# Second attention of the two layers: heads paired on row halves, full transposes, scores into two banks at a time

## The chip, the cores and the metric

One core of one Trainium2 chip runs the whole kernel as one program. TensorE (PE; PEld is its weight load), VectorE (DVE), ScalarE (ACT), GpSimd (POOL) and SyncE (SP) each run their own list of instructions in order and meet at semaphores. The metric is the device time of one execution in microseconds.

## The reference

Two blocks in float32 on 256 tokens of 1024 channels. The first block has two layers; each adds to x a gated sum of three mixers (latent attention MLA, a convolution, and the second attention, NSA) and then a feed-forward part. The second block, one layer with other attention, a recurrent mixer and a large expert lookup, isn't touched by the change. In NSA 8 query heads of 64 share 2 groups of keys and values, so that heads 0 to 3 use group 0 and heads 4 to 7 group 1:

```python
q = rope(rms_norm(q_raw.reshape(B, S, H, dh), g_q), pos, NSA_ROPE_DIM)      # H = 8 heads, dh = 64
k_cmp = rope(rms_norm(compress(kc, ...), g_k), cmp_pos, NSA_ROPE_DIM)       # 15 blocks, G = 2 groups
s_c = einsum('bqghd,bcgd->bghqc', qb, k_cmp) * scale                        # block scores, softmax, o_c
s_s = einsum('bqghd,bgqnkd->bghqnk', qb, k_sel) * scale                     # selected blocks, o_s
s_w = einsum('bqghd,bkgd->bghqk', qb, k_w) * scale                          # window, o_w
o = einsum('bshnd,bshn->bshd', stack([o_c, o_s, o_w]), sigmoid(gate_logits))
return o.reshape(B, S, H * dh) @ w_o
```

With 256 tokens there are only 4 blocks and the window spans all, so both the selected and the window attention are plain causal attention over 256 keys, with other keys and values each.

## The kernel before, in words

Everything of a layer stays in one SBUF tensor, `mem`; weights come through three slots (SP loads an item when PE has started the one two items earlier). PSUM's eight banks are two rings of four: PE fills a bank of the ACT ring or of the DVE ring, and ACT or DVE empties it. `open_` on PE waits until the bank is free, `take` on the other engine until it is full. Banks are used in one fixed order per ring; `sections` and `ACT_LAYERS` count them so that the second block starts at bank 0.

The order of all work is written out by hand, one function per engine: `layers_pe`, `layers_act`, `layers_v`. Around the change PE runs, per layer:

- the MLA scores, a gate chunk (`chunk_pair`, 16 matmuls of 128 rows by 256 columns), `kvcmp` (the compressed keys and values);
- `nkT` and `qnT`: transposes of the normed keys (2 sets by 2 groups) and queries (8 heads), 64 columns each, which leave everything on partitions 0 to 63; a gate chunk; the one transpose `kcmpT`; the transposes of the MLA probabilities (`probs_transposes`); a gate chunk;
- `Scmp`: block scores of 8 heads by 2 token tiles, 16 matmuls that stream 15 columns, into one bank; the MLA outputs (`outputs`, on column halves, 64 output columns each); a gate chunk;
- `scores(l, 1)`, called S1: for each head one bank with 128 and 256 columns; a gate chunk; transposes of the block probabilities and of the S1 probabilities; a gate chunk; `PVcmp`; outputs; two chunks of the MLA output projection (`mix`);
- `scores(l, 2)`, called S2; two more `mix` chunks; gate chunks, and so on to the merge of the three mixers.

DVE, in its own order: maxima of the MLA scores, probabilities, the compressed keys' norm and rope (`head_norm`, which waits for a square root from ACT), taps 0 to 14 of two chunks of the convolution, softmax of `Scmp`, taps 15 to 21, maxima of S1 (`score_maxima`, two reductions a head, then the bank is free), probabilities (`probabilities`: 1/sum, times the gate, times the exponentials), the remaining taps, and the outputs. ACT copies transposes out of the ACT ring, does the exponentials, and the tanh of the gates.

Of the kernel before, what the change touches and what calls it, by code (L numbers as in the profile page):

```python
# [48 lines left out]
ACT_LAYERS = 184  # L49
SECTIONS_ACT = sections(("layers", 1, ACT_LAYERS), ("attention", 1, 120))  # L50
SECTIONS_DVE = sections(("layers", 1, LAYERS * 64), ("attention", 1, 36))
# [124 lines left out]

def pack_weights1(a, l):
    w = a["w_in"][l]
    u = C_U
    c1 = [a[n][l].reshape(32, 64, P).transpose(1, 0, 2).reshape(64, -1) for n in ("w_cmp_k1", "w_cmp_v1")]  # L180
    gates = [[km(w[:, C_GM + m * D + h * 512:C_GM + m * D + (h + 1) * 512]) for h in range(2)] for m in range(3)]
    parts = [km(w[:, C_CQ:C_CKV]), km(w[:, C_CKV:C_U]), km(w[:, u + 512:u + 1024]), km(w[:, u:u + 512]),
             km(a["w_uq"][l]), km(a["w_ukv"][l]), km(w[:, C_KVN + 512:C_GM]),
             km(w[:, C_QN:C_KVN]), km(w[:, C_KVN:C_KVN + 512][:, KV_ORDER]),
             gates[0][0], np.concatenate(c1, 0), gates[0][1], gates[2][0], gates[2][1], km(a["w_o_mla"][l]),
             gates[1][0], gates[1][1], km(a["w_o_nsa"][l]), km(a["w_conv_out"][l])]
# [139 lines left out]
def build_program(nc, W1, V1, K1, W2_all, VV2, K2, R2, PU, PV, xin, cin, out):  # L326
# [75 lines left out]
    kc = sb(64)  # L402
# [9 lines left out]
    nkT = sb(1024, r2).rearrange("p (s g t) -> p s g t", s=2, g=NG)  # L412
# [91 lines left out]
    def layers_pe(pe):  # L504
# [62 lines left out]

        def probs_transposes(l, r):
# [30 lines left out]
        for l in range(LAYERS):  # L599
# [66 lines left out]
            mm(b[0:30, 0:64], hid[:, 120:150], V["k2"], True, True)  # L666
            for g in range(NG):
                for j in range(4):
                    last = mm(b[32 * j:32 * j + NCMP, 64 + 64 * g:128 + 64 * g],
# [10 lines left out]
            transposes(act_ring, l, "kcmpT", [kc[0:30, :]], 64)  # L680
# [13 lines left out]
            nsa_k = lambda r: lambda h: nkT[:, r - 1, h // 4, :]  # L694
            nsa_v = lambda r: lambda h, t: kvn[:, t, 384 + 256 * (r - 1) + 64 * (h // 4):384 + 256 * (r - 1) + 64 * (h // 4) + 64]
            pe.wait_ge(*qkT_ready.at(l, 1))
            scores(l, 1, lambda h: qnT[:, h, :], nsa_k(1), 64)
# [19 lines left out]
            scores(l, 2, lambda h: qnT[:, h, :], nsa_k(2), 64)  # L717
# [70 lines left out]
        assert len(act_ring.filled["layers"]) == ACT_LAYERS and len(dve_ring.filled["layers"]) == 64 * LAYERS  # L788


    def layers_act(act):
# [47 lines left out]
        for l in range(LAYERS):  # L839
# [70 lines left out]
            for s in range(2):  # L910
                copy_bank(l, "nkT", nkT[0:64, s, :, :], lambda b: b[0:64, :].rearrange("p (g t) -> p g t", g=NG))
            for h in range(0, 8, 2):
                copy_bank(l, "qnT", qnT[0:64, h:h + 2, :], lambda b: b[0:64, :].rearrange("p (h t) -> p h t", h=2))
            act.drain().then_inc(qkT_ready.sem, 1)
            head_roots(l, 4, 30, 1, 64)
            half_tanh(l, 0, 6)
            act.drain().then_inc(merge_gate_ready.sem, 1)
            copy_bank(l, "kcmpT", kcmpT[0:64, :], lambda b: b[0:64, 0:30])
# [57 lines left out]
    def layers_v(v):  # L976
# [86 lines left out]
        def probabilities(l, r):  # L1063
            for half in range(2):
# [4 lines left out]
                if r:  # L1069
                    g = gates.rearrange("p (t h n) -> p h t n", t=TT, h=NH)[:, hs, :, r]  # L1070
                    v.tensor_tensor(scl[:, hs, :], scl[:, hs, :], g, ALU.mult)
# [23 lines left out]
        for l in range(LAYERS):  # L1095
# [62 lines left out]
            v.tensor_copy(kc[0:30, :], b[0:30, 0:64])  # L1158
            for g in range(NG):
                for j in range(4):  # L1160
                    last = v.tensor_copy(vbd[32 * j:32 * j + NCMP, 2 * g + j // 2, (j % 2) * 64:(j % 2) * 64 + 64],
                                         b[32 * j:32 * j + NCMP, 64 + 64 * g:128 + 64 * g])
            last.then_inc(dve_ring.free, 1)
            v.drain().then_inc(vcmp_ready.sem, 1)
            head_norm(l, 4, kc[0:30, :].unsqueeze(1), V["g_k_nsa"])
            rope(kc[0:30, :].unsqueeze(1).unsqueeze(1), C["ccos"][0:30, :].unsqueeze(1),
                 C["csin"][0:30, :].unsqueeze(1)).then_inc(heads_ready.sem, 1)
            convolve((2, 3), range(0, 15))
            b = dve_ring.take(v, "Scmp").rearrange("p (t h n) -> p t h n", t=TT, h=NH)[:, :, :, 0:NCMP]
            v.tensor_tensor(scmp, b, bc(C["cmpmask"].rearrange("p (t n) -> p t n", t=TT), 2, NH), ALU.add).then_inc(dve_ring.free, 1)  # L1170
# [25 lines left out]
            for g in range(NG):  # L1196
                b = dve_ring.take(v, "PVcmp")
                v.tensor_copy(oTn[:, 2 * g:2 * g + 2, :], b.rearrange("p (c t) -> p c t", c=2)).then_inc(dve_ring.free, 1)
# [66 lines left out]
            v.sem_inc(layer_done.sem, 1)  # L1265
        dve_ring.check("layers")
# [1787 lines left out]
```

## Time and profile before

| | us |
|---|---|
| median of 3 runs | 2807.86 |
| lowest, highest | 2803.78, 2813.61 |
| span of the profiled execution (no other time of it is given) | 2812.3 |
| PE busy | 2580.8 |
| DVE busy | 1318.6 |
| ACT busy | 616.5 |

Times in a trace count from the span's start. A row of a stretch gives, for each engine, busy time and instructions; PEclk is the share of full clock that was granted to PE. In a timeline the brackets give the idle time before an instruction and who ended it. One fp32 matmul leaves two records, a transpose one. The first layer's second attention runs from about 153 to 256 us; the second layer repeats it 538 us later.

### The profile page before, as it was taken

To read this page: it belongs to the slowest core of one execution; us is meant where nothing else is said; L and a number is where in the kernel's file an instruction comes from. 1 tells how busy PE (TensorE), PEld (TensorE's weight loads), DVE (VectorE), ACT (ScalarE), POOL (GpSimd) and SP (SyncE) were. 2 spreads that over 40 slices of the span, in tenths; PEclk is the share of its full clock that TensorE was granted. 3 is DMA by queue.
4 is the path that set the end of the run, shared out by engine and by line. 5 is a ranking of instruction groups with operands and counts; after the bars stand their busy time and mean duration, and the time that the engine had idled before them with its cause. 6 is when DMAs were issued, how large, how long until landed. Compare 5 with 4: busy or idle time off the path is not lost.

```text
span 2812.3 us, 52389 instructions
## 1 busy us (share of the span) xinstructions
PE 2580.8 (92%) x22508; PEld 1798.1 (64%) x22508; DVE 1318.6 (47%) x2893; ACT 616.5 (22%) x1334; POOL 508.9 (18%) x402
## 2 busy tenths in 40 slices
PE   8999999999999999998999888889998987778777
PEld 6688685477887844444888887888876533333333
DVE  2873300147631102066375445444416677777765
ACT  2243000014320100115123544433002111111111
POOL 0000000000000000000004344332001554544452
PEclk9999999999999998999999999989999999989999
DMA  5423344343233446215310000001436999999997
GB/s 197 154 91 120 137 157 156 133 168 120 91 127 143 153 157 269 95 60 210 120 60 1 2 3 2 2 2 36 159 144 272 407 416 421 421 421 421 421 421 320
DMA packets 55653, 507.08 MB, mean 180 GB/s; under 512 B 6192, under 2 KB 6192, under 8 KB 7856
## 3 DMA queue, kind: packets, MB, share of 16 engines
q0 software_dynamic: 37056, 269.12, 23.2%
q1 hardware_dynamic: 18416, 235.41, 21.6%
q8 instruction: 129, 2.11, 0.3%
q14 instruction: 52, 0.43, 0.0%
HBM read 503.46 MB, written 1.05 MB: 179 GB/s over the span
## 4 chain that ended last, share of the span: by engine, by line
PE 70%; DVE 11%; DMA 10%; issue 2%; DVEq 2%; ACT 2%; PEld 2%; POOL 0%; ACTq 0%; PEldq 0%; SPq 0%; POOLq 0%
PE psum L518 34%; PE psum L1546 27%; DMA mem<-weights,mem 10%; PE psum L1997 4%; DVE mem L2881 4%; DVE mem L2374 2%; PE psum L745 2%; PEld psum L1546 2%; PE psum L534 1%; PE psum L1969 1%; DVEq L2495 1%; PE psum L1556 1%; DVE mem L2511 0%; DMA mem<-weights 0%; DVE mem L2547 0%
## 5 line engine op out<-in xcount | busy, mean ns | idle before, releaser
L1546 PE MATMUL psum<-mem 64*64 64x64 f32 (+5 forms) x16480 | 961.0, 263 | 75.1 <-DVEq L2661 21.2
L518 PE MATMUL psum<-mem 128*128 128x256 f32 (+9 forms) x4228 | 972.3, 400 | 4.2 <-ACTq L802 2.1
L1546 PEld LDWEIGHTS psum<-mem 64*64 64x64 f32 (+3 forms) x16480 | 778.3, 151 | 257.2 <-issue 150.5
L518 PEld LDWEIGHTS psum<-mem 128*128 128x128 f32 (+4 forms) x4228 | 710.3, 184 | 258.5 <-issue 170.1
L1997 PE MATMUL psum<-mem 128*128 128x512 f32 x1024 | 496.8, 643 | 123.3 <-ACT mem L2338 123.2
L1997 PEld LDWEIGHTS psum<-mem 128*128 128x128 f32 x1024 | 205.7, 206 | 408.0 <-issue 240.1
L3020 POOL DMA_INDIRECT mem<-weights,mem x256 | 317.2, 1239 | 530.2 <-PE psum L1997 266.6
L2881 DVE CUSTOM_DVE_ANT_0 mem<-mem 128x1024 f32<-128x1024 f32 x256 | 307.4, 1224 | 138.0 <-DMA mem<-weights,mem 131.6
L2931 POOL TENSOR_TENSOR mem<-mem 128x512 f32<-128x512 f32 (+2 forms) x132 | 186.4, 1431 | 674.4 <-PE psum L1546 497.0
L2374 DVE TENSOR_TENSOR mem<-psum,mem 128x512 f32<-128x512 f32 (+1 forms) x225 | 151.3, 683 | 286.2 <-PE psum L1546 258.9
L2374 DVE TENSOR_TENSOR mem<-mem 128x4 f32<-128x4 f32 (+7 forms) x219 | 148.3, 685 | 90.0 <-ACTq L2105 67.5
L2333 ACT ACTIVATE mem<-mem 128x4 f32<-128x4 f32 (+2 forms) x70 | 14.3, 205 | 512.3 <-DVE mem L2885 512.3
L1258 DVE TENSOR_TENSOR mem<-mem 128x512 f32<-128x512 f32 x32 | 22.1, 692 | 193.7 <-ACTq L960 193.7
L1049 DVE SCALAR_TENSOR_TENSOR mem<-mem 128x256 f32<-128x256 f32 x240 | 105.7, 481 | 9.0 <-issue 0.4
L1261 DVE TENSOR_TENSOR mem<-psum,mem 128x512 f32<-128x512 f32 x8 | 5.5, 692 | 205.5 <-PE psum L518 205.5
L1274 POOL DMA_DIRECT2D mem<-vectors x1 | 0.5, 538 | 549.3 <-DVEq L1265 549.3
L1276 POOL MEMSET mem<- 128x256 f32 x1 | 0.3, 311 | 503.6 <-ACT mem L963 503.6
L2338 ACT ACTIVATE mem<-mem 128x128 f32<-128x128 f32 x256 | 82.5, 390 | 33.0 <-DVE mem L2374 32.6
L814 ACT ACTIVATE mem<-psum 128x512 f32<-128x512 f32 (+5 forms) x94 | 48.5, 569 | 108.6 <-PE psum L518 104.6
L959 ACT ACTIVATE mem<-psum 128x512 f32<-128x512 f32 x32 | 19.1, 597 | 201.6 <-PE psum L518 201.6
L2237 ACT ACTIVATE mem<-psum 128x512 f32<-128x512 f32 x64 | 38.2, 598 | 111.5 <-PE psum L1546 108.2
L745 PE MATMUL psum<-mem 128*128 128x512 f32 x128 | 59.2, 623 | 3.8 <-DVEq L1247 3.8
(241 smaller groups left out, 1298.6 us busy)
## 6 DMA issues: line engine op xcount, KB each, us to landing
mem<-weights SPq DMA_DIRECT2D x100, 2048.0 KB, 7.3
mem<-weights SPq DMA_DIRECT2D x7, 1024.0 KB, 4.7
mem<-weights SPq DMA_DIRECT2D x2, 2176.0 KB, 8.1
mem<-weights,mem POOLq DMA_INDIRECT x256, 26.5
mem<-weights SPq DMA_DIRECT2D x2, 1536.0 KB, 8.0
mem<-weights SPq DMA_DIRECT2D x2, 1152.0 KB, 8.7
mem<-weights SPq DMA_DIRECT2D x2, 1120.0 KB, 4.9
mem<-x SPq DMA_DIRECT2D x2, 512.0 KB, 5.1
```

Source lines behind the costliest of these rows:

```text
L518: ins = pe.matmul(out, lhsT, rhs, start=start, stop=stop, skip_group_check=skip)
L745: ins = pe.matmul(b, mg[:, k, t * P:(t + 1) * P], w[half][:, k, :], start=k == 0, stop=k == 7)
L814: return A(dst, src(b) if src else b, func).then_inc(act_ring.free, 1)
L1049: v.scalar_tensor_tensor(cacc[:, c, :], src, w, cacc[:, c, :], ALU.mult, ALU.add)
L1546: ins = pe.matmul(out, lhsT, rhs, start=start, stop=stop, skip_group_check=skip)
L1997: last = pe.matmul(psum[:, 4 + 2 * t + half, :], diag[:, n % DIAGS, :], rows_uv[buf_of[n]][:, D + half * 512:D + (half + 1) * 512], start= ...
L2237: A(Dm[:, d * 512:(d + 1) * 512], banks[2 * d], ACT.Copy)
L2338: A(diag[:, n % DIAGS, :], ident, ACT.Copy, scale=g1[:, n:n + 1]).then_inc(diag_ready.sem, 1)
L2374: return v.tensor_tensor(o, a, b, op)
L2881: v.tensor_tensor_reduce(u, u, h2[:, t, :], 1.0, 0.0, ALU.mult, ALU.add, actp[:, n:n + 1])
L2931: return pool.tensor_tensor(o, a, b, op)
L3020: pool.indirect_dma_start(out=rows_uv[buf_of[n]], out_offset=None, in_=UV, in_offset=bass.IndirectOffsetOnAxis(ap=eidx_u[:, n:n + 1], axis ...
```

## The change

Queries are packed in the order 0, 4, 1, 5, 2, 6, 3, 7 (the weights of q and of the output projection are reordered on the host), so one full 128x128 transpose leaves head i on partitions 0 to 63 and head i+4 on 64 to 127; the two key groups lie likewise. Scores of the two heads of a pair read the two row halves and go to two banks, which are opened together. The block scores do the same. The compressed keys are made twice side by side, so that each row half has its copy of both groups. The products of the block probabilities are cut into column halves. The diff, cut to its core:

```diff
-ACT_LAYERS = 184
+ACT_LAYERS = 180
+DVE_LAYERS = 132
+HEAD_ORDER = np.concatenate([np.arange(64 * h, 64 * h + 64) for i in range(4) for h in (i, i + 4)])
...
+        def paired_scores(l, r):
+            for i in range(4):
+                b = [open_(dve_ring, l, f"S{r}") for _ in range(NG)]
+                for g in range(NG):
+                    rows_ = slice(64 * g, 64 * g + 64)
+                    mm(b[g][:, 0:P], qnT[rows_, i, 0:P], nkT[rows_, r - 1, 0:P], True, True)
+                for g in range(NG):
+                    rows_ = slice(64 * g, 64 * g + 64)
+                    mm(b[g][:, P:3 * P], qnT[rows_, i, P:T], nkT[rows_, r - 1, :], True, True).then_inc(dve_ring.full, 1)
...
-            mm(b[0:30, 0:64], hid[:, 120:150], V["k2"], True, True)
+            for g in range(NG):
+                mm(b[0:30, 64 * g:64 * g + 64], hid[:, 120:150], V["k2"], True, True)
...
-            for s in range(2):
-                transposes(act_ring, l, "nkT", [nk[:, s, t, g, :] for g in range(NG) for t in range(TT)], 64)
+            transposes(act_ring, l, "nkT", [nk[:, s, t, :, :].rearrange("p g n -> p (g n)") for s in range(2) for t in range(TT)])
-            for h in range(0, 8, 2):
-                transposes(act_ring, l, "qnT", [qn[:, t, h + j, :] for j in range(2) for t in range(TT)], 64)
+            for i in range(0, 4, 2):
+                transposes(act_ring, l, "qnT", [qn[:, t, 2 * (i + j):2 * (i + j) + 2, :].rearrange("p h n -> p (h n)")
+                                                for j in range(2) for t in range(TT)])
...
-            b = open_(dve_ring, l, "Scmp")
+            b = [open_(dve_ring, l, "Scmp") for _ in range(NG)]
             for t in range(TT):
-                for h in range(8):
-                    g = h // 4
-                    last = mm(b[:, t * T + h * 32:t * T + h * 32 + NCMP], qnT[0:64, h, t * P:(t + 1) * P],
-                              kcmpT[0:64, g * NCMP:(g + 1) * NCMP], True, True)
-            last.then_inc(dve_ring.full, 1)
+                for i in range(4):
+                    for g in range(NG):
+                        rows_ = slice(64 * g, 64 * g + 64)
+                        last = mm(b[g][:, t * P + i * 32:t * P + i * 32 + NCMP], qnT[rows_, i, t * P:(t + 1) * P],
+                                  kcmpT[rows_, g * NCMP:(g + 1) * NCMP], True, True)
+                        if (t, i) == (TT - 1, 3):
+                            last.then_inc(dve_ring.full, 1)
-            scores(l, 1, lambda h: qnT[:, h, :], nsa_k(1), 64)
+            paired_scores(l, 1)
...
-            for g in range(NG):
+            for i in range(0, 4, 2):
                 b = open_(dve_ring, l, "PVcmp")
                 for j in range(2):
-                    last = mm(b[:, j * T:(j + 1) * T], vbd[:, 2 * g + j, :], pcT[:, g, :], True, True)
+                    for g in range(NG):
+                        last = mm(b[64 * g:64 * g + 64, j * T:(j + 1) * T], vbd[:, 2 * g + i // 2, 64 * j:64 * j + 64], pcT[:, g, :],
+                                  True, True, skip=True)
...
-            scores(l, 2, lambda h: qnT[:, h, :], nsa_k(2), 64)
+            paired_scores(l, 2)
...
+        while len(dve_ring.filled["layers"]) % 4:
+            open_(dve_ring, l, "pad")
+            pe.drain().then_inc(dve_ring.full, 1)
```

On DVE the compressed keys' norm and rope work on 30x128 in place of 30x64, the mask of the block scores is added by two instructions of 128x2x60 in place of one, and the gate factor of `probabilities` is multiplied by two instructions a half in place of one. ACT copies three banks of full height where it copied six of 64 partitions. PE pads the ACT ring by two banks and the DVE ring by two at the end of the layers.

Before, on PE, from `kvcmp` to the gate chunk behind the queries' transposes (L534 is the transpose, L518 the matmul):

```order
L518 MATMUL psum<-mem 30x64 [waits dve_bank_free,hidden_ready]
L518 MATMUL psum<-mem 15x64 x8
L534 MATMUL psum<-mem 64x128 [waits act_bank_free,heads_ready]
L534 MATMUL psum<-mem 64x128 x3
L534 MATMUL psum<-mem 64x128 [waits act_bank_free]
L534 MATMUL psum<-mem 64x128 x3
L534 MATMUL psum<-mem 64x128 [waits act_bank_free,heads_ready]
L534 MATMUL psum<-mem 64x128 x3
L534 MATMUL psum<-mem 64x128 [waits act_bank_free]
L534 MATMUL psum<-mem 64x128 x3
L534 MATMUL psum<-mem 64x128 [waits act_bank_free]
L534 MATMUL psum<-mem 64x128 x3
```

The changed kernel at the same place (L538 is now the transpose, L522 the matmul):

```order
L522 MATMUL psum<-mem 30x64 [waits dve_bank_free,hidden_ready]
L522 MATMUL psum<-mem 30x64
L522 MATMUL psum<-mem 15x64 x8
L538 MATMUL psum<-mem 128x128 [waits act_bank_free,heads_ready]
L538 MATMUL psum<-mem 128x128 x3
L538 MATMUL psum<-mem 128x128 [waits act_bank_free,heads_ready]
L538 MATMUL psum<-mem 128x128 x3
L538 MATMUL psum<-mem 128x128 [waits act_bank_free]
L538 MATMUL psum<-mem 128x128 x3
L522 MATMUL psum<-mem 128x256 [waits act_bank_free]
```

Six banks of four transposes have become three (the sixth of before isn't shown), and `kvcmp` has one matmul more.

Before, on PE, S1 (its first five heads of eight):

```order
L518 MATMUL psum<-mem 128x128 [waits dve_bank_free,qkT_ready]
L518 MATMUL psum<-mem 128x256
L518 MATMUL psum<-mem 128x128 [waits dve_bank_free]
L518 MATMUL psum<-mem 128x256
L518 MATMUL psum<-mem 128x128 [waits dve_bank_free]
L518 MATMUL psum<-mem 128x256
L518 MATMUL psum<-mem 128x128 [waits dve_bank_free]
L518 MATMUL psum<-mem 128x256
L518 MATMUL psum<-mem 128x128 [waits dve_bank_free]
L518 MATMUL psum<-mem 128x256
```

The changed kernel, S1 whole (four pairs):

```order
L522 MATMUL psum<-mem 128x128 [waits dve_bank_free,qkT_ready]
L522 MATMUL psum<-mem 128x128
L522 MATMUL psum<-mem 128x256 x2
L522 MATMUL psum<-mem 128x128 [waits dve_bank_free]
L522 MATMUL psum<-mem 128x128
L522 MATMUL psum<-mem 128x256 x2
L522 MATMUL psum<-mem 128x128 [waits dve_bank_free]
L522 MATMUL psum<-mem 128x128
L522 MATMUL psum<-mem 128x256 x2
L522 MATMUL psum<-mem 128x128 [waits dve_bank_free]
L522 MATMUL psum<-mem 128x128
L522 MATMUL psum<-mem 128x256 x2
```

The number of matmuls and columns is the same; a pair's four stand together, and one wait covers two banks.

Before, on DVE, the norm of the compressed keys:

```order
L1158 COPY mem<-psum 30x64 [waits dve_bank_full]
L1161 COPY mem<-psum 15x64 x8
L1010 TENSOR_TENSOR mem<-mem 30x64
L1012 TENSOR_REDUCE mem<-mem 30x1
L1014 RECIPROCAL mem<-mem 30x1 [waits head_root_ready]
L1016 TENSOR_TENSOR mem<-mem 30x64
L1018 TENSOR_TENSOR mem<-mem 30x64
```

The changed kernel:

```order
L1181 COPY mem<-psum 30x128 [waits dve_bank_full]
L1184 COPY mem<-psum 15x64 x8
L1031 TENSOR_TENSOR mem<-mem 30x128
L1033 TENSOR_REDUCE mem<-mem 30x2
L1035 RECIPROCAL mem<-mem 30x2 [waits head_root_ready]
L1037 TENSOR_TENSOR mem<-mem 30x128
L1039 TENSOR_TENSOR mem<-mem 30x128
```

The list is the same, at twice the columns; the reciprocal waits for the root from ACT as before.

## Rows read from the trace of the kernel before

**Rows 1.** the page's head and first part: engine, busy us, share, instructions.

```profile
span 2812.3 us, 52389 instructions
...
PE 2580.8 (92%) x22508; PEld 1798.1 (64%) x22508; DVE 1318.6 (47%) x2893; ACT 616.5 (22%) x1334; POOL 508.9 (18%) x402
```

**Rows 2.** waits of PE up to 1100 us: total us, times, longest us.

```profile
PE psum L745 <- DVEq L1247: 3.8, 2, 1.9
...
PE psum L518 <- ACT mem L814: 2.1, 2, 1.0
```

**Rows 3.** the chain that ended last, 0 to 900 us: start us, us, piece.

```profile
153.88 2.74 PE psum L534 x24
...
166.45 36.35 PE psum L518 x192
...
704.87 36.34 PE psum L518 x192
```

**Rows 4.** busy time by stretch: us, each engine's busy us, PEclk, DMA share, GB/s.

```profile
173.30:178.20 4.90, 4.90 (x33) 4.82 (x32) 1.71 (x4) 0.60 (x1) 0.00 (x0) 0.74 0.02 7
178.20:183.10 4.90, 4.90 (x34) 3.66 (x34) 3.63 (x12) 1.00 (x2) 0.00 (x0) 0.57 0.01 3
190.20:195.60 5.40, 5.40 (x33) 4.69 (x32) 4.23 (x28) 2.13 (x8) 0.00 (x0) 1.00 0.00 0
214.50:217.30 2.80, 2.80 (x33) 2.36 (x32) 1.38 (x2) 0.00 (x0) 0.00 (x0) 1.00 0.00 0
224.40:229.80 5.40, 5.40 (x33) 4.70 (x32) 5.00 (x29) 1.52 (x7) 0.00 (x0) 1.00 0.02 6
1459.30:1461.10 1.80, 1.80 (x33) 1.80 (x32) 1.80 (x2) 1.18 (x2) 0.00 (x0) 1.00 0.00 0
```

**Rows 5.** busy time by stretch, where the granted clock is low.

```profile
178.20:182.40 4.20, 4.20 (x27) 3.25 (x29) 3.00 (x11) 1.00 (x2) 0.00 (x0) 0.50 0.01 4
301.90:305.30 3.40, 3.40 (x5) 1.35 (x4) 0.00 (x0) 0.00 (x0) 0.00 (x0) 0.50 0.41 111
714.90:721.70 6.80, 6.80 (x39) 5.25 (x39) 4.53 (x15) 1.32 (x3) 0.00 (x0) 0.50 0.00 0
```

**Rows 6.** timeline around two table loads, ACT and DVE: start us, us, instruction.

```profile
144.27 1.28 ACT L820 ACT_TABLE_LOAD   x1
...
144.68 0.17 DVE L1060 TENSOR_SCALAR mem<-mem 128x8 f32<-128x8 f32 x1
...
154.48 3.00 ACT L814 ACTIVATE mem<-psum 64x512 f32<-64x512 f32 x6 [0.41 <-PE psum L534]
...
157.58 1.28 ACT L810 ACT_TABLE_LOAD   x1
...
159.20 0.15 DVE L1014 RECIPROCAL mem<-mem 30x1 f32<-30x1 f32 x1 [1.86 <-ACT mem L810]
```

**Rows 7.** timeline of DVE, 173 to 192 us.

```profile
172.69 2.39 DVE L1049 SCALAR_TENSOR_TENSOR mem<-mem 128x256 f32<-128x256 f32 x5
178.39 0.41 DVE L1170 TENSOR_TENSOR mem<-psum,mem 128x240 f32<-128x240 f32 x1 [3.31 <-PE psum L518]
...
182.16 6.60 DVE L1049 SCALAR_TENSOR_TENSOR mem<-mem 128x256 f32<-128x256 f32 x14
191.26 0.29 DVE L1056 CUSTOM_DVE_ANT_0 mem<-psum,mem 128x128 f32<-128x128 f32 x1 [2.50 <-PE psum L518]
...
191.83 0.28 DVE L1056 CUSTOM_DVE_ANT_0 mem<-psum,mem 128x128 f32<-128x128 f32 x1
```

**Rows 8.** timeline, 197 to 216 us.

```profile
202.35 1.22 DVE L1074 TENSOR_TENSOR mem<-mem 128x1024 f32<-128x1024 f32 x1
...
205.67 8.50 PEld L518 LDWEIGHTS psum<-mem 128*128 128x128 f32 x40
```

**Rows 9.** timeline, 216 to 262 us.

```profile
225.36 0.29 DVE L1056 CUSTOM_DVE_ANT_0 mem<-psum,mem 128x128 f32<-128x128 f32 x1 [0.16 <-PE psum L518]
...
229.84 13.68 PEld L518 LDWEIGHTS psum<-mem 128*128 128x128 f32 x64 [0.33 <-issue]
```

More of the change, by code:

```diff
@@ L46, in sections @@
     return out
-ACT_LAYERS = 184
+ACT_LAYERS = 180
 SECTIONS_ACT = sections(("layers", 1, ACT_LAYERS), ("attention", 1, 120))
-SECTIONS_DVE = sections(("layers", 1, LAYERS * 64), ("attention", 1, 36))
+DVE_LAYERS = 132
+SECTIONS_DVE = sections(("layers", 1, DVE_LAYERS), ("attention", 1, 36))
 ITEMS1 = ([("cq", 3072), ("ckv", 2304), ("u_gate", 4096), ("u_a", 4096), ("uq_ukv", 4352), ("kvn2", 2240),
@@ L411, in build_program @@
     pcT = sb(512, r1 + 1472).rearrange("p (g t) -> p g t", g=NG)
-    nkT = sb(1024, r2).rearrange("p (s g t) -> p s g t", s=2, g=NG)
+    nkT = sb(512, r2).rearrange("p (s t) -> p s t", s=2)
     kcmpT = sb(30, r2 + 1024)
@@ L909, in layers_act @@
             half_tanh(l, 0, 4)
[L910 to L913, printed above, removed]
+            copy_bank(l, "nkT", nkT, lambda b: b.rearrange("p (s t) -> p s t", s=2))
+            for i in range(0, 4, 2):
+                copy_bank(l, "qnT", qnT[:, i:i + 2, :], lambda b: b.rearrange("p (h t) -> p h t", h=2))
             act.drain().then_inc(qkT_ready.sem, 1)
-            head_roots(l, 4, 30, 1, 64)
+            head_roots(l, 4, 30, NG, 64)
             half_tanh(l, 0, 6)
             act.drain().then_inc(merge_gate_ready.sem, 1)
-            copy_bank(l, "kcmpT", kcmpT[0:64, :], lambda b: b[0:64, 0:30])
+            copy_bank(l, "kcmpT", kcmpT, lambda b: b[:, 0:30])
             act.drain().then_inc(kcmpT_ready.sem, 1)
@@ L1069, in probabilities @@
                 if r:
-                    g = gates.rearrange("p (t h n) -> p h t n", t=TT, h=NH)[:, hs, :, r]
-                    v.tensor_tensor(scl[:, hs, :], scl[:, hs, :], g, ALU.mult)
+                    for j in range(2):
+                        i = 2 * half + j
+                        g = gates.rearrange("p (t g i n) -> p i g t n", t=TT, g=NG, i=4)[:, i, :, :, r]
+                        v.tensor_tensor(scl[:, 2 * i:2 * i + 2, :], scl[:, 2 * i:2 * i + 2, :], g, ALU.mult)
                     v.drain()
@@ L1161, in layers_v @@
                     last = v.tensor_copy(vbd[32 * j:32 * j + NCMP, 2 * g + j // 2, (j % 2) * 64:(j % 2) * 64 + 64],
-                                         b[32 * j:32 * j + NCMP, 64 + 64 * g:128 + 64 * g])
+                                         b[32 * j:32 * j + NCMP, 128 + 64 * g:192 + 64 * g])
             last.then_inc(dve_ring.free, 1)
             v.drain().then_inc(vcmp_ready.sem, 1)
-            head_norm(l, 4, kc[0:30, :].unsqueeze(1), V["g_k_nsa"])
-            rope(kc[0:30, :].unsqueeze(1).unsqueeze(1), C["ccos"][0:30, :].unsqueeze(1),
+            head_norm(l, 4, kc[0:30, :, :], V["g_k_nsa"])
+            rope(kc[0:30, :, :].unsqueeze(1), C["ccos"][0:30, :].unsqueeze(1),
                  C["csin"][0:30, :].unsqueeze(1)).then_inc(heads_ready.sem, 1)
             convolve((2, 3), range(0, 15))
-            b = dve_ring.take(v, "Scmp").rearrange("p (t h n) -> p t h n", t=TT, h=NH)[:, :, :, 0:NCMP]
-            v.tensor_tensor(scmp, b, bc(C["cmpmask"].rearrange("p (t n) -> p t n", t=TT), 2, NH), ALU.add).then_inc(dve_ring.free, 1)
+            for g in range(NG):
+                b = dve_ring.take(v, "Scmp")[:, 0:T].rearrange("p (t h n) -> p t h n", t=TT, h=4)[:, :, :, 0:NCMP]
+                v.tensor_tensor(scmp[:, :, 4 * g:4 * g + 4, :], b, bc(C["cmpmask"].rearrange("p (t n) -> p t n", t=TT), 2, 4),
+                                ALU.add).then_inc(dve_ring.free, 1)
             v.drain()
@@ L1195, in layers_v @@
             v.sem_inc(conv_ready.sem, 1)
-            for g in range(NG):
+            for i in range(0, 4, 2):
                 b = dve_ring.take(v, "PVcmp")
-                v.tensor_copy(oTn[:, 2 * g:2 * g + 2, :], b.rearrange("p (c t) -> p c t", c=2)).then_inc(dve_ring.free, 1)
+                v.tensor_copy(oTn[:, i:i + 2, :], b.rearrange("p (c t) -> p c t", c=2)).then_inc(dve_ring.free, 1)
             v.drain()
@@ L1265, in layers_v @@
             v.sem_inc(layer_done.sem, 1)
+        while len(dve_ring.emptied["layers"]) < DVE_LAYERS:
+            dve_ring.take(v, "pad")
+            v.sem_inc(dve_step, 1)
+            v.drain().then_inc(dve_ring.free, 1)
         dve_ring.check("layers")
```

17 lines of the change are left out of this document (8 added, 9 removed).

## Prediction

> **What bounds the kernel now.** I read the page's head first, then what PE waited for, then the chain that ended last, then the stretches around the second attention. PE is busy for 92% of a span of 2812.3 us [rows 1]. The two layers take the first 1090 us or so, and in them PE's waits are few: two of 1.9 us at the merge, two of 1.0 us on ACT, no wait on a weight transfer and none on DVE's release of a bank [rows 2]. The chain from the transposes of nk and qn to the transposes of the second probabilities is PE alone: 36.35 us without a gap in the first layer, 36.34 in the second [rows 3]. So the layers are worth what their PE work is worth, and I work out one layer (the first) and double it. A time saved on PE there is kept only while DVE and ACT deliver in time, which is what must be checked at each wait.
>
> In that stretch two places run at a low clock. The block scores (Scmp) and the outputs of the first attention take 4.9 us each at a mean granted clock of 0.74 and 0.57 [rows 4]; from within Scmp on the clock stands at 0.50, its 1.2 GHz level, through most of the outputs, and in the second layer for 6.8 us [rows 5]. What came before the fall is Scmp itself: 16 matmuls that stream 15 columns each. The same outputs at full clock take 2.8 us [rows 4].
>
> **The change part by part.** Each fp32 matmul leaves two records in the trace, a transpose one.
>
> *Transposes.* nk and qn take 24 transposes of 64 columns per layer, now 12 of 128. 24 take 2.74 us [rows 3], so 0.114 each; both stream 128 columns, so 12 fewer save 1.37 us. The extra matmul for the second copy of the compressed keys costs at most two such steps; I take 0.1. Net 1.3 us off PE.
>
> *Block scores.* The new form is heads i and i+4 on row halves 0 to 63 and 64 to 127, into two banks. The trace has that form already, in the other block: 16 matmuls of 64 rows by 128 columns streaming 64, alternating row halves and two banks, take 1.80 us [rows 4], which is 0.225 for a pair and so for two at once. Scmp has 16, streaming fewer columns, so I take 1.8 us and 0.3 for the step to the next group: 2.1 instead of 4.9, 2.8 saved. Bounds: 0 if they don't overlap and the clock falls as before, 3.0 at most.
>
> *The clock.* With 1.8 us of thin matmuls in place of 4.9, I take it that the clock does not fall, so the outputs take 2.8 us in place of 4.9: 2.1 saved. If it falls, 0 or a loss: that is a rival. So far 1.3 + 2.8 + 2.1 = 6.2, and PE reaches the first scores of the second attention (S1) at 190.2 - 6.2 = 184.0.
>
> *Is DVE ready?* The chain on DVE is: norm of the compressed keys, convolution, Scmp's softmax, convolution, S1. The norm waits for a root from ACT, and ACT starts its table load at 157.58, 0.1 after the six copies of nkT and qnT that began at 154.48 end [rows 6]. Another load starts at 144.27, before the DVE result that its activation waits for (144.68) [rows 6], so the load follows the copies and not the wait. Three copies of 0.6 instead of six of 0.5 end near 156.0; then the sums of squares are last and DVE's reciprocal can start near 157.9 instead of 159.20: 1.3 earlier, bounded by 0 and 1.5. Against it, the norm and rope on twice the columns cost some 0.3. So DVE is free for Scmp at about 174.1 where the convolution row now ends at 175.08 [rows 7]. Scmp ends on PE at 172.0 + 2.1 = 174.1, read at 174.3, where DVE now takes it at 178.39 after 3.31 us of waiting: 4.1 ahead. The mask is now added in two halves instead of one instruction, +0.2. The convolution that ends at 182.16 + 6.60 = 188.76 [rows 7] then ends at 184.9.
>
> *S1.* PE's first pair starts at 184.0. DVE now takes its first head 1.06 after PE's start (191.26 against 190.2), so at 185.05, and 184.9 is just in time. Two heads together last as long as one alone, 5.4 / 8 = 0.67 [rows 4]. The first two pairs fill the ring's four banks by 185.4. Then the pair waits: it opens both banks before its first matmul, and everything behind it on PE waits too. DVE needs 0.57 a head (191.26 to 191.83 [rows 7]), so two banks are free at 186.3 and the next two at 187.6. PE leaves S1 near 188.3: 4.3 us instead of 5.4. Gain 1.1, bounded by 0 and 2.7. PE is now 7.3 ahead.
>
> The Trainium skill, in "TensorEngine Tiling (Array Packing)", section "Theoretical Speedup", gives up to twice the speed where a small dimension is 64 or less; by that S1 and S2 would take 2.7 us each, an estimate. Its section "PSUM Bottleneck" limits this by evacuation; the DVE row above bears that out, and the sum goes by the row.
>
> *Second probabilities.* The gate chunk after S1 takes as long as before. The last DVE product for the second half ends at 202.35 + 1.22 = 203.57; the twelve transposes that need it (1.37) end as the next chunk starts at 205.67 [rows 8], so they begin near 204.3. DVE is ahead by 6.2, less 0.3 for the gate product that is now two instructions: ready at 197.7. PE would want it at 197.0. A wait of some 0.6 to 0.7 is new; 0.6 is given back.
>
> *Block outputs.* Four matmuls of 128 output columns become eight of 64 on column halves, as the outputs have them, where 64-column matmuls run side by side: 32 records in 2.8 us [rows 4], in which 16 of 256 and 16 of 128 columns alone would fill 5. I take 0, bounds 0 and +1.7.
>
> *S2.* The same with DVE entering at 225.36, after it has emptied the last mix bank. The chunk behind S2 begins at 229.84 [rows 9] and opens the bank of the fifth head; by the pace of 0.57 that is free near 228.5. Gain 1.1 to 1.4, I take 1.1.
>
> *The rest.* ACT has three copies fewer, and is not last anywhere here but at the norm above. At the layers' end PE gets four pad drains and DVE two, where the trace of before has none; bounds 0 and 0.8 us, I take 0.4.
>
> Sum per layer: 6.2 + 1.1 - 0.6 + 1.1 = 7.8, twice is 15.6, less 0.4: 15.2 us. The page gives no time of the profiled execution but its span, 2812.3, which lies 0.16% above the median of the runs, 2807.86, and within their range (2803.78 to 2813.61). Taken off the median: 2792.7, so 2793 us.
>
> **Rivals.** *The pairs starve PE and the clock falls there.* In S1 PE waits 0.9 and 0.65 us close together, in S2 about as much. The merge wait of 1.9 us is followed by 3.4 us at 0.50 in the first layer, which costs 1.7; the wait of 1.0 is followed by no fall [rows 2, 5]. 1.5 us lies between. Falls after S1 (1.7, of which the new 0.6 wait hides a part: 1.1) and S2 (1.7) cost up to 2.8 a layer: 2793 + 5.6 = 2798.
>
> *The clock falls at Scmp all the same,* as its thin stretch of 1.8 us is about the length of the merge wait. If it stays low as long as now, 3.4 us are lost ahead of S1: PE and DVE arrive 3.4 later, so 4.4 of the 7.8 are left: 8.8 - 0.4 off, 2799.5.
>
> *DVE doesn't limit the scores:* full halving, 2.7 each at S1 and S2 and no new wait: 1.3 + 2.8 + 2.1 + 5.4 = 11.6 a layer, 2785. The pace of 0.57 speaks against it.
>
> *The row halves do not overlap here,* so the change does not do what it says: only the transposes remain, 2.6 - 0.4, 2805.7. The stretch at 1459.30 speaks against it.
>
> *Slower: the clock stays low from Scmp to S2.* One mechanism, PE's bursts at DVE's pace, with each fall as long as the 6.8 us of now, so 3.4 lost each at Scmp, S1 and S2. The first leaves 4.4 a layer, the other two take 6.8: 2.4 lost a layer, 2813. It decides for slower from the third long fall per layer on. Against it: paired S1 still has PE at work for 2.7 of 4.3 us.
>
> **How the numbers follow.** Forecast 0.43 (2793), falls after S1 and S2 0.22 (2798), Scmp's fall 0.20 (2799.5), full halving 0.04, no overlap 0.06, slower 0.05. About 0.3%, 8.4 us, is what a measurement of this kernel can tell from no change, so faster means under 2799.4: nearly all of the forecast, two thirds of the first rival, half of the second, all of full halving: 0.42 + 0.15 + 0.10 + 0.04, rounded to 0.70. Slower by as much 0.04; within, 0.26. The range runs from 2787, between forecast and full halving, to 2802, past both clock rivals with the runs' own spread of some 0.2%.
>
> **What would show it.** Right: Scmp near 2 us at clock 1.00; no low clock through the first outputs; S1 near 4.3 us with new PE waits on DVE's L1057 release (in the new numbering, the second score reduction) of about 0.9 and 0.7; a new short wait of PE ahead of the second probabilities; ACT's root at about 157.6; layers shorter by about 15 us and the rest unchanged. Wrong: low clock still within the outputs or newly in the chunks behind S1 and S2; S1 at 2.7 us (DVE doesn't limit) or 5.4 (no overlap); PE waiting more than 1 us for the second probabilities; any difference in the second block beyond its start.

## The result and the profile after

| | before | changed |
|---|---|---|
| median (runs) of the first comparison, us | 2801.84 (13) | 2785.18 (13) |
| median (runs) over all comparisons | 2802.0 (66) | 2784.4 (25) |
| lowest, highest | 2790.92, 2813.61 | 2776.61, 2800.81 |
| profiled execution: time, span | not given, 2812.3 | 2778.69, 2776.9 |

The ratio is 0.9933 with an interval of [0.9916, 0.9951]: 16.7 us by the medians, where the forecast's sum said 15.2. The predicted 2793 is 7.8 too high, and 2785.18 lies 1.8 under the lower end of the range.

The page's head of the changed kernel, against [rows 1]:

```profile
span 2776.9 us, 52411 instructions
PE 2539.6 (91%) x22504; PEld 1761.7 (63%) x22504; DVE 1318.1 (47%) x2903; ACT 613.3 (22%) x1328; POOL 505.7 (18%) x402
```

PE has 41 us less busy time with nearly as many instructions, so they last less long, and not all of that is the change: 18 us of it lie in the second block (1507.76 against 1489.82 us in the two stretches), which the change does not touch. In these two traces that block is 16.4 us shorter (1704.1 against 1720.5), and the forecast named any such difference as a sign of being wrong; the unedited traces below show that it varies by as much on its own.

The chain that ended last in the changed kernel (start us, us, piece), against [rows 3]:

```profile
153.86 1.46 PE psum L538 x12
...
165.18 19.69 PE psum L522 x136
...
187.41 8.03 PE psum L522 x40
195.44 1.75 PE psum L538 x16
197.19 1.53 PE psum L538 x12
198.72 19.45 PE psum L522 x120
...
220.61 14.94 PE psum L522 x72
```

The unbroken 36.35 us of PE are now cut at S1 and at S2 (between 198.72 + 19.45 and 220.61), where steps of DVE stand in the chain. The 24 transposes, 2.74 us, are now 12 in 1.46 us.

Waits of PE up to 1100 us (total, times, longest), against [rows 2]:

```profile
PE psum L764 <- DVEq L1272: 3.8, 2, 1.9
PE psum L522 <- DVE mem L1078: 3.3, 8, 0.8
...
PE psum L522 <- ACT mem L836: 2.1, 2, 1.0
...
PE psum L1575 <- issue: 0.6, 1, 0.6
```

Two lines are new: the wait on the second score reduction (L1078), 1.65 us a layer, and 0.6 us at the first matmul of the second block, behind the pads (empty banks that PE fills at the layers' end so that the rings start again at bank 0).

Stretches (us, busy us of PE, PEld, DVE, ACT, POOL, PEclk, DMA share, GB/s): Scmp, the first outputs, S1, S2, and the second layer's Scmp with the start of its outputs, against [rows 4, 5]:

```profile
172.05:174.15 2.10, 2.10 (x35) 2.04 (x36) 1.79 (x5) 0.60 (x1) 0.00 (x0) 1.00 0.00 0
174.15:176.95 2.80, 2.80 (x33) 2.37 (x32) 1.97 (x7) 0.95 (x3) 0.00 (x0) 1.00 0.03 6
183.85:188.25 4.40, 3.38 (x33) 2.24 (x32) 3.87 (x26) 1.29 (x4) 0.00 (x0) 1.00 0.00 0
217.15:221.45 4.30, 3.67 (x33) 2.18 (x32) 3.89 (x25) 0.69 (x3) 0.00 (x0) 1.00 0.01 4
...
700.50:704.00 3.50, 3.50 (x51) 3.24 (x52) 2.93 (x9) 0.60 (x1) 0.00 (x0) 1.00 0.04 16
```

Scmp takes 2.1 us and the outputs 2.8, both at clock 1.00, as forecast. S1 and S2 last 4.4 and 4.3, with PE idle for 1.0 and 0.6 us in them while DVE is busy for 3.9: DVE sets their length. The first of S1's two waits is 0.83 us and the second 0.18, where the forecast had 0.9 and 0.65.

DVE and ACT of the changed kernel around the root, Scmp and S1 (start us, us, instruction, idle before), against [rows 6, 7]:

```profile
154.49 1.57 ACT L836 ACTIVATE mem<-psum 128x512 f32<-128x512 f32 x3 [0.55 <-PE psum L538]
...
156.16 1.28 ACT L832 ACT_TABLE_LOAD   x1
...
157.78 0.15 DVE L1035 RECIPROCAL mem<-mem 30x2 f32<-30x2 f32 x1 [0.36 <-ACT mem L832]
```

```profile
174.08 0.47 DVE L1194 TENSOR_TENSOR mem<-psum,mem 128x120 f32<-128x120 f32 x2 [0.23 <-PE psum L522]
...
177.91 6.60 DVE L1070 SCALAR_TENSOR_TENSOR mem<-mem 128x256 f32<-128x256 f32 x14
184.95 0.29 DVE L1077 CUSTOM_DVE_ANT_0 mem<-psum,mem 128x128 f32<-128x128 f32 x1 [0.43 <-PE psum L522]
```

The table load did follow the copies (156.16), not the sums of squares (DVE's reduction starts at 157.15), and the reciprocal starts at 157.78 (forecast: 157.9). DVE takes Scmp at 174.08 and S1 at 184.95 (174.3 and 185.05).

PE's matmuls and weight loads at S1 and the second probabilities:

```profile
186.30 0.93 PE L522 MATMUL psum<-mem 64*128 64x128 f32 x8 [0.83 <-DVE mem L1078]
187.41 8.03 PE L522 MATMUL psum<-mem 64*128 64x128 f32 x40 [0.18 <-DVE mem L1078]
```

```profile
188.26 6.77 PEld L522 LDWEIGHTS psum<-mem 128*128 128x128 f32 x32 [0.33 <-issue]
...
197.19 1.29 PEld L538 LDWEIGHTS psum<-mem 128*128 128x128 f32 x12 [0.24 <-DVE mem L1097]
198.45 6.78 PEld L522 LDWEIGHTS psum<-mem 128*128 128x128 f32 x32
```

The third pair goes at 186.30 as worked out; the fourth goes at 187.41, not 187.6, and waits only 0.18 us for its banks. The chunk that began at 205.67 [rows 8] begins at 198.45: the new wait ahead of the second probabilities is 0.24 on the weight loads, not 0.6.

### The profile page after: what moved, and what is told of

Same layout as the page of the kernel before. It is cut to its first block, busy times and chain, and to the rows that moved or that the text cites. A ratio compares the mean times of both kernels' runs of the same rounds, so it can differ in the third digit from the quotient of the medians.

```text
span 2776.9 us, 52411 instructions
## 1 busy us (share of the span) xinstructions
PE 2539.6 (91%) x22504; PEld 1761.7 (63%) x22504; DVE 1318.1 (47%) x2903; ACT 613.3 (22%) x1328; POOL 505.7 (18%) x402
## 4 chain that ended last, share of the span: by engine, by line
PE 69%; DVE 13%; DMA 9%; issue 2%; DVEq 2%; ACT 2%; PEld 2%; POOL 0%; ACTq 0%; PEldq 0%; SPq 0%; POOLq 0%
PE psum L522 34%; PE psum L1575 26%; DMA mem<-weights,mem 9%; DVE mem L2910 4%; PE psum L2026 4%; DVE mem L2403 3%; PE psum L764 2%; PEld psum L1575 2%; PE psum L538 1%; PE psum L1998 1%; DVEq L2524 1%; PE psum L1585 0%; DMA mem<-weights 0%; DVE mem L2868 0%; DVE mem L2576 0%
## 5 line engine op out<-in xcount | busy, mean ns | idle before, releaser
L1575 PE MATMUL psum<-mem 64*64 64x64 f32 (+5 forms) x16480 | 943.9, 261 | 78.0 <-DVEq L2690 21.2
L522 PE MATMUL psum<-mem 128*128 128x256 f32 (+10 forms) x4248 | 954.3, 397 | 7.5 <-DVE mem L1078 3.3
L1575 PEld LDWEIGHTS psum<-mem 64*64 64x64 f32 (+3 forms) x16480 | 765.6, 149 | 255.5 <-issue 149.9
L522 PEld LDWEIGHTS psum<-mem 128*128 128x128 f32 (+5 forms) x4248 | 691.7, 182 | 262.5 <-issue 167.9
L836 ACT ACTIVATE mem<-psum 128x512 f32<-128x512 f32 (+4 forms) x88 | 45.7, 569 | 104.4 <-PE psum L522 100.2
L764 PE MATMUL psum<-mem 128*128 128x512 f32 x128 | 55.8, 594 | 3.8 <-DVEq L1272 3.8
```

The source lines that it names most:

```text
L522: ins = pe.matmul(out, lhsT, rhs, start=start, stop=stop, skip_group_check=skip)
L764: ins = pe.matmul(b, mg[:, k, t * P:(t + 1) * P], w[half][:, k, :], start=k == 0, stop=k == 7)
L836: return A(dst, src(b) if src else b, func).then_inc(act_ring.free, 1)
L1575: ins = pe.matmul(out, lhsT, rhs, start=start, stop=stop, skip_group_check=skip)
```

## The experiments

Two marks are used throughout. The first, called the mark (the expectations say landmark), is the start of the second block's first matmul: 1091.85 us before and 1072.79 after. The second is the distance between the starts of S1 in the two layers, 528.48 us in the changed kernel; it holds one whole layer without the head and the tail of the program. A low stretch is one in which the granted clock is 0.50; 3.4 us of it on busy PE cost 1.7 us. The merge wait is PE's wait of 1.9 us for DVE (L745, now L764) ahead of the merge matmuls, one in each layer.

**The changed kernel, unedited.**

> The changed kernel once more, unedited. Landmark in all these runs: the start of the second block's first matmul (before 1091.85, changed 1072.79 us in the two traces so far). Theory (the change acts in the layers only; what else differs between two runs is how long the second block runs at the low clock): landmark within 3 us of 1073, total within 2775 to 2800, and run to run the total falls with the mean granted clock. Rival (the second block is also faster by 16 us for good, 1704 against 1720): the second block again within 3 us of 1704. Also: does the clock again stay high after the merge waits of 1.9 us? If that was luck, a fall of 3.4 us (1.7 lost) shows after one or both.

2787.36 us (6 runs) against 2804.01 (17), 0.9939 [0.9924, 0.9954]. Mark 1074.19, with one 3.4 us stretch at the low clock, behind the first merge wait. S1 to S1 530.16: 528.48 + 1.7. Its second block took 1719.7 us, so 1704 is not the changed kernel's own length.

**The kernel before, unedited.**

> The kernel before once more, unedited. Theory: landmark within 3 us of 1092; second block anywhere from 1695 to 1725 with its low-clock time, not fixed near 1720. Rival: second block again within 3 us of 1720, 16 above the changed kernel. The median of its runs tells which level the forecast should have started from: 2807.9 (the three runs of then) or about 2801.

2800.42 us (12 runs), ratio 0.9991 [0.9981, 1.0002]: the level is about 2801, not 2807.9. Mark 1089.33. The clock fell at Scmp in both layers (6.8 and 3.4 us) and behind one of the two merges. Its second block took 1715.6 us, in the first trace 1720.5: its length varies without any edit.

**Block scores of one row half after the other**, so that they do not overlap; the rest as changed.

```diff
-            for t in range(TT):
-                for i in range(4):
-                    for g in range(NG):
+            for g in range(NG):
+                for t in range(TT):
+                    for i in range(4):
...
+                last.then_inc(dve_ring.full, 1)
```

> The changed kernel, but the block scores run first on the one row half (8 matmuls), then on the other, so that they don't overlap; all else as in the changed kernel. Theory (overlap shortens the thin stretch, and that keeps the clock up): Scmp takes 3.7 us at full clock or up to 4.9 instead of 1.9, the clock falls to 0.5 within it or behind it in both layers for 3.4 or 6.8 us, the outputs behind it take up to 4.9 instead of 2.8, and the landmark comes 4 to 9 us later than 1073. Rival (the clock's rise had another cause): Scmp longer by 1.8 a layer, clock at 1.00 all through the outputs, landmark later by 2 to 4 us.

Mark 1078.34, 5.5 later. Stretches of this kernel (PE, PEld, DVE, ACT, POOL, PEclk, DMA share, GB/s as above), the fall of layer 0 and Scmp in layer 1:

```profile
174.40:181.20 6.80, 6.80 (x39) 5.25 (x39) 4.52 (x15) 1.31 (x3) 0.00 (x0) 0.50 0.01 2
704.70:708.00 3.30, 3.30 (x33) 3.22 (x32) 2.00 (x5) 0.60 (x1) 0.00 (x0) 1.00 0.03 12
```

In layer 0, the first, the clock fell for 6.8 us, as in the kernel before; in layer 1 it did not, where the theory had a fall in both. There the cost is clean: S1 to S1 is 529.84, 1.36 more, and Scmp's own records span 3.06 instead of 1.70, also 1.36. So of Scmp's shortening the overlap is 1.36 a layer, and the rest is the clock.

> The changed kernel with the block scores of one row half after those of the other, a second time: the first time the clock fell at the block scores in layer 0 (6.8 us at the low level) and not in layer 1. Theory (the length of the thin stretch, 3.1 us here against 1.8, brings the fall, but not surely): the clock falls in at least one layer again, where it has fallen in none of the six block scores in pairs seen in traces without that edit and without an edit of the transposes. Rival (the one fall was chance, and the paired form is as prone): no fall in either layer.

Again with this edit, the clock fell in both layers, 3.4 us each:

```profile
174.70:178.10 3.40, 3.40 (x22) 2.72 (x23) 1.94 (x7) 0.40 (x1) 0.00 (x0) 0.51 0.00 0
...
707.20:710.60 3.40, 3.40 (x25) 2.84 (x22) 2.48 (x10) 1.00 (x2) 0.00 (x0) 0.50 0.00 0
```

S1 to S1 531.52: 528.48 + 1.36 + 1.7. Three falls in four serial block scores of 3.1 to 3.4 us, none in 18 in pairs of 1.7 us (nine traces, two layers each): the longer thin stretch brings the fall, but not surely.

**ACT's three copies as six halves**, which makes ACT late again and leaves PE's and DVE's lists alone.

```diff
-            copy_bank(l, "nkT", nkT, ...)
+            for tag, dst in (("nkT", nkT), ("qnT", qnT[:, 0:2, :]), ("qnT", qnT[:, 2:4, :])):
+                b = act_ring.take(act, tag).rearrange("p (h t) -> p h t", h=2)
+                A(dst[0:64], b[0:64], ACT.Copy)
+                A(dst[64:128], b[64:128], ACT.Copy).then_inc(act_ring.free, 1)
```

> The changed kernel, but ACT copies each of the three banks of nkT and qnT in two halves of 64 partitions: six copies of 0.5 us as before, so its table load starts 1.3 to 1.5 us later; PE and DVE keep their lists. Theory (DVE enters S1 just as the first pair is full, so it is close to late): the reciprocal behind the root moves from 157.78 to about 159.1, DVE enters Scmp 1.1 later and S1 about 1 us later than 184.95, PE waits longer in S1 by about 1, landmark later by 1 to 2.5 us. Rival (DVE has slack there, PE alone sets S1): S1 starts at 184.95 as now, landmark unchanged within 0.3 us.

ACT of this kernel between the transposes and the root:

```profile
154.25 0.59 ACT L934 ACTIVATE mem<-psum 64x512 f32<-64x512 f32 x1 [0.55 <-PE psum L538]
154.86 0.59 ACT L935 ACTIVATE mem<-psum 64x512 f32<-64x512 f32 x1
...
157.98 1.28 ACT L832 ACT_TABLE_LOAD   x1
```

These copies go 0.61 us apart, those of before 0.50 (3.00 for six, [rows 6]), so the edit makes ACT later than it was before: from the first matmul of `kvcmp` to the reciprocal it is 6.61 us (152.99 to 159.60), in the kernel before 5.84 (153.36 to 159.20) and in the changed kernel 4.55 (153.23 to 157.78). The reciprocal starts 1.82 later than in the changed kernel, and DVE enters S1 at 186.37. Mark 1078.53, 5.7 later, where 1 to 2.5 were expected. Waits of PE and the stretches behind S1 in both layers:

```profile
PE psum L522 <- DVE mem L1079: 6.4, 7, 2.5
```

```profile
188.40:191.80 3.40, 3.37 (x14) 2.13 (x12) 2.78 (x20) 2.82 (x13) 0.00 (x0) 0.50 0.00 0
720.80:724.20 3.40, 3.40 (x11) 2.52 (x8) 2.05 (x16) 3.40 (x16) 0.00 (x0) 0.51 0.35 82
```

PE now waits 2.48 us at the third pair instead of 0.83, and behind it the clock falls, in both layers; that fall was not expected and is 1.7 of the 2.87 us that S1 to S1 is longer (531.35). So a late ACT costs up to 2.9 us a layer. What ACT's exact lateness of before would cost, 0.8 us less of it, was not run, nor whether the clock would fall then. A fall behind S1 is the forecast's first rival; it came where DVE enters S1 2.7 us behind PE, not in the changed kernel, where it is 1.1 us and the wait 0.83.

**Each transpose of keys and queries twice.**

```diff
-                last = pe.transpose(b[0:rows_, at:at + n], src, ident[0:n, 0:n])
+                for _ in range(times):
+                    last = pe.transpose(b[0:rows_, at:at + n], src, ident[0:n, 0:n])
```

> The changed kernel with each of the 12 transposes of keys and queries issued twice (same result, 12 more records of 0.114 us, 1.37 us of PE work a layer, and as much delay of the copies behind them). Landmark: start of the second block's first matmul, 1072.79 and 1074.19 in the two traces of the changed kernel. Theory (PE's sum counts as it stands only where DVE is ahead; at S1 DVE arrives with 0.4 us to spare and PE then waits 0.8 + 0.2 us for it): the root on ACT comes 1.4 later, DVE enters S1 about 1.0 to 1.4 later, and the layers are 1.0 to 1.4 longer each: landmark 1075.0 to 1076.5. Rival (the saving in transposes is hidden and worth nothing, the gain is all at the block scores): landmark within 0.7 of 1073.5.

Mark 1077.41 with one low stretch behind the first merge, so 1075.7 without. S1 to S1 531.48, less 1.7: 1.30 a layer for 1.37 of added transposes. DVE, which waits for Scmp, comes as much later as PE (at S1 1.6 us both, 186.56 and 185.50), so the transposes' cost is not hidden: nearly all of their saving is kept.

**One bank at a time:** the heads of a pair issued one after the other in S1 and S2.

```diff
-                b = [open_(dve_ring, l, f"S{r}") for _ in range(NG)]
...
+                    b = open_(dve_ring, l, f"S{r}")
```

> The changed kernel with the full scores of a pair (S1 and S2) issued one head after the other, each opening one bank, so that row halves no longer alternate and the two banks are not awaited together. Theory (DVE's pace of 0.57 us a head sets S1 and S2, not the pairing): the first two pairs take 2.7 instead of 1.4 us but DVE enters S1 later than PE anyway; S1 lasts 4.3 to 5.0, PE waits on the second score reduction nearly vanish, landmark within 1.5 of 1073.5. Rival (the pairing itself is worth the 1.1 us each of S1 and S2 that were forecast): S1 and S2 back at 5.4 each, landmark about 4.4 later, 1078.

Mark 1073.09, S1 to S1 528.37: no difference. Weight loads of this kernel in S1:

```profile
184.38 1.28 PEld L522 LDWEIGHTS psum<-mem 64*128 64x128 f32 x16 [0.33 <-issue]
186.15 2.18 PEld L522 LDWEIGHTS psum<-mem 64*128 64x128 f32 x16 [0.48 <-DVE mem L1076]
```

The first four heads still take 1.3 us, where 2.7 was expected: heads on opposite row halves overlap though each is issued whole before the next. The first records of the two start at 184.379 and 184.393, and the first head's own 256 columns, which stand between them in the program, start at 184.704. So a matmul on one row half started ahead of an earlier one on the other. The Trainium skill, "TensorEngine Tiling (Array Packing)", "Key Properties", says that tiles operate independently, and this trace agrees. The last four then go 0.556 us apart, at DVE's pace. Opening two banks at a time is thus worth nothing here; what makes S1 shorter is the row halves, and DVE's pace limits it.

**PE work put into the new waits:** four matmuls of the next gate chunk between pairs 2 and 3 of S1, the second half of the probabilities' transposes behind the next chunk, a mix chunk between the halves of S2; ACT and DVE in the same order.

```diff
+            paired_scores(l, 1, (0, 1))
+            gate_part(0, range(4))
+            paired_scores(l, 1, (2, 3))
+            gate_part(0, range(4, 8))
...
+            for half in range(2):
+                paired_scores(l, 2, (2 * half, 2 * half + 1))
+                chunk_pair(dve_ring, l, "mix", oTm, mix, 4, 4 + 2 * half)
```

> The changed kernel with other PE work put where PE waits for DVE: four matmuls of the next gate chunk between pairs 2 and 3 of S1; the second half of the second probabilities' transposes behind the next gate chunk; one of the two mix chunks between the halves of S2. Theory (the new waits cost 0.8 + 0.2 at S1, 0.24 ahead of the second half, about 1.0 at S2 a layer, and cover for them turns them into work): 1.5 to 2.3 us a layer off, landmark 1069 to 1071 where the changed kernel has 1072.79 and 1074.19, and the median of runs 3 to 5 us lower than the changed kernel's. Rival (the filler only shifts the wait to the next step, as DVE's probabilities and outputs set the end): waits of PE appear at the second probabilities or at the mix chunks, landmark 1072.5 to 1074.5 and no difference in the median.

2784.54 us (6 runs), 0.9938 [0.9922, 0.9954] of the kernel before; the 3 to 5 us less than the changed kernel's median (2784.4 over all its runs) that were expected are not there. Mark 1071.53 with a low stretch behind the first merge. S1 to S1 526.60 without its 1.7: 1.9 a layer less, as expected (1.5 to 2.3). The wait on the score reductions is gone from PE's list.

> Only the first two edits of the filled version (S1 and the second probabilities' transposes); S2 as in the changed kernel. Theory: the two share of the layer's gain is 0.8 to 1.2 us, landmark 1070.5 to 1072. Rival (DVE's chain is last behind S1): landmark 1072.5 to 1074.5, with a PE wait of about 1 us ahead of the second half of the probabilities.

With the first two edits alone S1 to S1 is 527.10: S1 and the probabilities' transposes give 1.4 a layer (0.8 to 1.2 expected), S2 0.5. The mark is 1071.74, with a low stretch behind the second merge.

> The filled version once more, beside the changed kernel on one chip. Between the starts of S1 in the two layers lay 528.5 us in the changed kernel and 526.6 in the filled one (its low-clock stretch behind the merge taken off at 1.7). Theory: the gain of 1.9 us a layer is real and adds to the whole: 3.8 us, 0.14%, so a median 2 to 5 us below the changed kernel's in this job, with overlapping intervals. Rival (what is gained in the layers is given back in the second block): the second block 3 us or more longer than its low-clock time accounts for, medians equal within 1 us.

> The changed kernel, unedited, as the partner of the filled version in this job, and a third look at its layers. Theory (the sum of the steps is 15.2 us, and the rest of the measured difference is the chance of falls behind the merges and the level of the runs): start of the second block's first matmul 1072.5 plus 1.7 for each low-clock stretch behind a merge, 528.5 us between the starts of S1 plus 1.7 if the first merge has one. Rival (the sum was too small by the 1.5 to 3.6 us that the medians and ratios show beyond it): a start at or below 1071 in a trace without such stretches.

On one chip: filled 2783.85 (6 runs), mark 1068.18 and S1 to S1 526.61; changed 2781.22 (6 runs), mark 1073.02, S1 to S1 528.48. The intervals of the ratios to before overlap: 0.9934 [0.9921, 0.9948] and 0.9929 [0.9915, 0.9944]. The changed kernel's mark and distance are as its theory had them. The layers of the filled one are again 1.9 us shorter each (4.8 at the mark, of which 1.1 stand there already ahead of `kvcmp`, where the program is the same), and the medians do not show it. The second block of the filled kernel took 1712.2 us with 190.1 at the low clock, of the changed one 1702.5 with 169.2; at the 0.35 us per us of the fit at the end, the 20.9 us of low clock account for 7.3 of those 9.7 us. That the second block gives the gain back for another reason is thus not shown, nor is the filled version shown to be faster: its median is 2.6 us higher, where 2 to 5 lower were expected.

**The kernel before, for its merges.**

> The kernel before, unedited, for a third look at the clock behind its two merge waits of 1.9 us. So far 3 of 4 of them were followed by 3.4 us at the low level; in the traces of the changed kernel and its variants 4 of 22. If the difference is chance, one or none of the two here falls; if the kernel before is more prone to it, both do. Either way, with 1.7 taken off for each such stretch, the second block's first matmul starts at 1088.0 (1088.45 and 1087.63 so far), against 1072.8 in the changed kernel; a value more than 1 us off would put the 15.2 us of the forecast's sum in doubt.

Mark 1089.07, one of two merges with a low stretch. By the expectation that is the answer of chance, but two waits can't settle it. Less 1.7 the mark is 1087.4, within the 1 us that was allowed. At Scmp of the second layer the clock fell for 3.4 us, as in the second trace of this kernel and not for 6.8 as in the first.

## Why the prediction missed its range though the steps held

- *Transposes, 1.3 a layer:* mis-sized by a little. Scmp starts 1.29 earlier (172.09 against 173.38), but 0.13 of that is there at the first matmul of `kvcmp` already. From there to Scmp it is 20.02 us in every trace of the kernel before and 18.86 in every one of the changed one: 1.16. Twelve transposes more cost 1.30.
- *Block scores and clock, 2.8 + 2.1:* right in both stretches of the first layer. Serial block scores show the split: 1.36 by overlap at full clock, the rest by the clock. The forecast took the fall of the second layer as long as its trace showed it, 6.8 us; in the two other traces of the kernel before it lasts 3.4, and S1 to S1 is 6.6 us shorter with the change, not 8.2 (1.7 taken off for each low stretch behind a merge).
- *DVE ready in time:* right, and needed. With ACT's copies in six halves, later than before the change, up to 2.9 a layer are lost.
- *S1, 1.1, S2, 1.1:* PE has gained 6.31 ahead of S1 and 7.37 behind it (6.2 and 7.3 forecast; 0.13 less counted from `kvcmp`). The chunk behind S2 loads its weights at 221.46 instead of 229.84 [rows 9]: 8.4 ahead. That S1 agrees to 0.1 us is in part luck: by the forecast's own pace of 0.57 the second two banks are free 1.14 behind 186.3, at 187.4 as measured, not at 187.6, and the last pair takes 0.86 us until the next chunk starts (187.41 to 188.26), not 0.67. In the same way S2's fifth bank is free at 228.2 by that pace, not 228.5.
- *Second probabilities, -0.6:* mis-sized, measured -0.15 by the weight loads (7.37 to 7.22), -0.23 by the matmuls.
- *Block outputs, 0:* right; PE's lead is 7.14 at their first matmul and 7.21 behind the outputs.
- *Pads, -0.4 in all, bounds 0 and 0.8:* within the bounds. From the last merge matmul of the second layer to the second block it is 223.19 us instead of 222.25, 0.94 more: 0.66 of it at the second block's first matmul, behind the pads, and 0.28 at the transposes of the second norm (853.82 against 873.60). There DVE starts a step 0.50 us after the one before, in the kernel before 0.13; why stays open, and the forecast had no term for it.
- *The sum, 15.2:* between the two traces shown above, the layers are 8.25 and 8.23 shorter (7.8 forecast); less 0.94, and with the 0.13 ahead of `kvcmp`, that makes 15.7. With 1.7 taken off for each low stretch behind a merge, the marks are 1088.45, 1087.63 and 1087.37 before, and 1072.79, 1072.49 and 1073.02 after: 15.05 by the means, of which 0.6 lie ahead of `kvcmp`, where the program is the same.

So between these two traces each term is off by less than 1 us over both layers, and the errors nearly cancel. What failed is the step from the sum to the time, "Taken off the median: 2792.7". That median was of three runs. Over 66 runs the median is 2802.0; of medians of three drawn from them at random, 9 in 10 lie between 2798.7 and 2807.8, and 2807.86 is at that edge. 15.2 off 2802.0 would have been 2786.8. The range made the error count: the runs' spread, put at 0.2%, was added at its upper end only, while the lower end, 2787, came from a rival of the mechanism and left nothing for the level. The runs of the kernel before spread from -0.4 to +0.4% about their median.

A smaller part was not in the sum at all: falls of the clock behind the merge wait. They followed 4 of 6 such waits in three traces of the kernel before, 1 of 6 in three of the changed one, and 4 of 22 if its variants are counted in. At 1.7 each, 1.0 fewer per execution would account for 1.7 us of the 2.4 by which the medians over all runs (17.6) exceed the sum. Whether it is chance stays open.

Of the rivals, the fall behind S1 appeared only where DVE was made later; the fall at Scmp only where Scmp was made longer; full halving is refuted by PE's waits on L1078, no overlap by Scmp's 2.1 us, the slower case by clock 1.00 in all these stretches. A second block that became faster for good by 16 us is refuted too: the changed kernel's took 1704.1, 1719.7 and 1702.5 us, the one before's 1720.5, 1715.6 and 1717.0. A smaller difference is not excluded by six traces, but little is left for one: of the 17.6 us between the medians, 15.05 and 1.7 lie ahead of the mark.

## What to carry to other kernels

A pair of row halves gives back its full half only where the consumer keeps up: work out when the consumer arrives and at what pace it frees banks, and the time follows, here to 0.1 us. Work that streams few columns can cost as much in the clock behind it (1.7 to 3.4 us here) as in itself (3.06 us). A fall seen in one trace need not be as long in the next. Before taking a difference off a median of three runs, ask how far that median may lie off, and put that on both ends of the range.

## What was not expected of the hardware

- The second block's length follows its time at the low clock: 1700.3 us with 160.4 us low, 1721.7 with 215.7. Over the 14 traces the correlation is 0.90 and a straight line has 0.35 us per us. Over the changed kernel's 25 runs, time and mean clock correlate at -0.84. Beside this spread (2776.61 to 2800.81) the filled version's 3.7 us did not show.
- The fall of the clock is not certain after the same work: merge waits of 1.9 us brought it in some executions and not in others, and at Scmp of the kernel before it lasted 6.8 or 3.4 us.
- A matmul on one row half can start ahead of an earlier one on the other (184.393 against 184.704 in the kernel with one bank at a time), so row halves overlap without alternating in the program.
- Ahead of and behind matmuls on row halves the weight loads stand idle for 0.33 us (the idle before 184.38 and 188.26 above). On PE that is only 0.31 us between the starts of two matmuls that otherwise follow at 0.216 us, so about 0.1 us each time. The Trainium skill, "TensorEngine Tiling (Array Packing)", "Key Properties", says that a change of tiling mode drains TensorE, without a price; these gaps fit a drain, and no run here separates it from another cause.
